# Ring of 28 weight units on memory shared by stages, with an earlier square sum of x and a bank of its own for the past's sums

### What does this kernel compute?

```python
z = rmsnorm(x, g_attn) @ w_in                      # D_MODEL 2048, one combined projection
gq, gk, gv, gr, ga1, fq, fk, fv, ff, gate_a, gate_b = split(z)
log_a = log_sigmoid(ga1 @ w_gla_a2 + b_gla_a) / 16 # decay of the gated linear attention
lf    = log_sigmoid(ff + b_fox_f)                  # decay of the forgetting attention
o_gla, state = gla(gq, gk, gv, log_a, state_gla)   # 4 heads, keys 128, values 256
o_fox = fox(fq, fk, fv, lf, pages of cache_k, cache_v, cache_lf)   # 8 heads of 128, 2 pages of 128 keys
merged = sigmoid(gate_a) * (norm(o_gla) * silu(gr) @ w_pa) + sigmoid(gate_b) * (o_fox @ w_pb)
x = x + merged @ w_o
x = x + (silu(h @ w_gate) * (h @ w_up)) @ w_down   # h = rmsnorm(x, g_ffn), D_FF 5632
y = rmsnorm(x, g_final)
```

### What was edited?

The ring gets 28 units. The 4 MB come from memory that stages now share: the past's keys and `fox_k` lie in the area of x, the past's values in the area of GLA's mix, the narrow weights and the small sums in the area of the turned tokens, `states` in the gates. So some loads are issued at other times, and some writers wait for the last reader of their area. The narrow projection, the square sum, the columns, the decays and the past's sums are hung at earlier units. The past's sums are turned in bank MIX instead of LEFT, so that the first turned tokens no longer wait for `past_read`. Four PSUM banks are zeroed by products with zeros on TensorE instead of a memset on VectorE.

```diff
-RING, QUAD = 20, 4
+RING, QUAD = 28, 4
-AT_NARROW, AT_SQUARES, AT_COLUMNS, AT_DECAY, AT_PAST = 5, 7, 10, 12, 19
+AT_NARROW, AT_SQUARES, AT_COLUMNS, AT_DECAY, AT_PAST = 2, 3, 8, 10, 17
...
-        area_k = sb("area_k", [P, PAGES * FH * DH])
-        area_v = sb("area_v", [P, PAGES * FH * DH])
+        o_fox = area_x[:, D:D + 2 * DV].rearrange("p (n c) -> p n c", n=2)
+        fox_k = area_x[:, 0:FH * T].rearrange("p (h t) -> p h t", h=FH)
+        keys_past = area_x[:, FH * T:FH * T + PAGES * FH * DH].rearrange("p (g h k) -> p g h k", g=PAGES, h=FH)
+        z_f, e_f, lf_prior, lf_sums = (area_t[0:FH, at:at + T] for at in (1288, 1552, 2872, 3136))
+        past_sums = area_t[0:FH, 3400:3400 + PAGES * PAGE]
+        values_past = area_d[:, 768:768 + PAGES * FH * DH].rearrange("p (g n) -> p g n", g=PAGES)
+        states = gates[:, 2:4, :].rearrange("p n (h v) -> p (n h) v", h=2)
...
# GpSimd
-            pool.dma_start(states[:, :, :], state_gla).then_inc(on["states_landed"], 16)
-            pool.wait_ge(on["za_done"], 1)
-            pool.wait_ge(on["lf_ready"], 1)
+            pool.wait_ge(on["x_summed"], 1)
             for g in range(PAGES):          # the past's keys
...
+            pool.wait_ge(on["lf_ready"], 1)
+            pool.dma_start(lfT, lf_rows[:, 0:MINE]).then_inc(on["lf_stored"], 16)
+            pool.wait_ge(on[f"bank_read_{J['gr'] % 2}"], READ["gr"])
+            pool.dma_start(states[:, :, :], state_gla).then_inc(on["states_landed"], 16)
+            pool.wait_ge(on["units_done"], GV_END + 1)
+            pool.memset(probs_own, 0.0).then_inc(on["probs_own_set"], 1)
             for g in range(PAGES):          # the past's values
...
# ScalarE
+                        if i == 0:
+                            act.wait_ge(on["fox_rows_ready"], 2)
                         act.wait_ge(on["tokens_turned"], i + 1)
...
+                        if job == "ga0":
+                            act.wait_ge(on["turns_done"], TURNS["fq"])
+                        if job == "ga1":
+                            act.wait_ge(on["gla_o_turned"], 1)
+                        if job == "gb0":
+                            act.wait_ge(on["state_sample_stored"], 16)
...
+                        if i == 0:
+                            act.wait_ge(on["k_own_ready"], 1)
                         act.activation(mix_f[:, 2 * i:2 * i + 2, :], bank3(LEFT + i % 2, 0, 2, 2 * P), ACT.Copy)
...
# VectorE
-                    dve.tensor_copy(fox_rows[:, SEQ:2 * SEQ], bank(LEFT, 0, SEQ, FH)).then_inc(on["past_read"], 1)
+                    dve.tensor_copy(fox_rows[:, SEQ:2 * SEQ], bank(MIX, 0, SEQ, FH)).then_inc(on["past_read"], 1)
+            dve.memset(zeros, 0.0).then_inc(on["zeros_set"], 1)
-            dve.memset(psum[:, 0:4, :], 0.0)
...
# TensorE
-                        last = turn(bank(LEFT, PAGE * g, PAGE, FH), lf_past[:, g, :])
+                        last = turn(bank(MIX, PAGE * g, PAGE, FH), lf_past[:, g, :])
...
                         if i >= 2:
                             pe.wait_ge(on["tokens_read"], i - 1)
                         else:
-                            pe.wait_ge(on["past_read"], 1)
+                            pe.wait_ge(on["z_a_ready"], 1)
...
                 if u == AT_QK:
                     pe.wait_ge(on["gla_qk_ready"], 1)
+                    pe.wait_ge(on["past_read"], 1)
...
+            pe.wait_ge(on["zeros_set"], 1)
+            for b in range(4):
+                add(bank(b), zeros[:, 0:P], zeros, start=True, stop=True)
             pe.wait_ge(on["banks_set"], 1)
```

More of the change, by code:

```diff
@@ L194 @@
 x_landed_0 x_landed_1 x_landed_2 x_landed_3 bank_read_0 bank_read_1 units_done y_first_ready y_stored pool_steps pages_landed
-rows_landed narrow_landed banks_set a2_landed ones_set restart_set strips_set states_landed index_ready lf_past_landed za_done
+rows_landed narrow_landed zeros_set banks_set a2_landed ones_set restart_set strips_set states_landed heads_set index_ready lf_past_landed za_done
 lf_ready keys_landed x_sum_done fox_rows_ready values_landed lf_stored probs_own_set state_end_ready state_prompt_stored
@@ L240, in hybrid_step @@
         hidden_tok = area_g[:, 3520:3520 + WIDE]
+        narrow = area_t[:, 0:KT * 32].rearrange("p (k c) -> p k c", k=KT)
+        a2 = area_t[:, 512:512 + GH * DK]
+        narrow_out = area_t[:, 1024:1024 + T]
+        z_f, e_f, lf_prior, lf_sums = (area_t[0:FH, at:at + T] for at in (1288, 1552, 2872, 3136))
+        past_sums = area_t[0:FH, 3400:3400 + PAGES * PAGE]
         x_tok = area_t[:, :].rearrange("p (s d) -> p s d", s=2)
@@ L247, in hybrid_step @@
         squared = area_t[:, 3200:3200 + WIDE]
-        squares = [area_d[:, n * 4 * T:(n + 1) * 4 * T] for n in range(3)] + [area_v[:, 0:4 * T]]
+        squares = [area_d[:, n * 4 * T:(n + 1) * 4 * T] for n in range(3)] + [area_t[:, 1816:1816 + 4 * T]]
         mean_x = squares[2][:, 0:T]
@@ L252, in hybrid_step @@
         mix_g = area_d[:, 0:KT * (P + ENDS)].rearrange("p (k c) -> p k c", k=KT)
[L253 to L266, removed]
+        probs_t = area_d[:, 0:2 * 2 * P].rearrange("p (s c) -> p s c", s=2)
+        probs_own = area_d[:, 512:512 + 2 * P].rearrange("p (g c) -> p g c", g=2)
+        values_past = area_d[:, 768:768 + PAGES * FH * DH].rearrange("p (g n) -> p g n", g=PAGES)
+        fox_k_own = area_d[:, 2816:2816 + FH * MINE].rearrange("p (h t) -> p h t", h=FH)
+        v_s = area_s[:, 0:DV]
+        v_tok = area_s[:, 0:WIDE]
         gla_k = area_s[:, :].rearrange("p (h t) -> p h t", h=GH)
@@ L273, in hybrid_step @@
         gates = sb("gates", [P, 4, WIDE])
+        zeros = gates[:, 0, :]
         restart = gates[:, 1, 0:T]
         gate_e = gates[:, 2, :]
[L276 to L281, removed]
+        states = gates[:, 2:4, :].rearrange("p n (h v) -> p (n h) v", h=2)
+        tok_q, tok_r = gates[:, 0, :], gates[:, 1, :]
+        o_gla = gates[:, 1, :].rearrange("p (n c) -> p n c", n=2)
         rstd_x = sb("rstd_x", [P, T])
@@ L293, in hybrid_step @@
         k_end = sb("k_end", [ENDS, SEQ])
+        fox_heads = k_end[0:FH, :]
         k_end_s = sb("k_end_s", [P, GH, NT])
@@ L399, in _ @@
                 pool.indirect_dma_start(keys_past[:, g, :, :].rearrange("p h k -> p (h k)"), None, cache_kT, at).then_inc(on["keys_landed"], 16)
-            pool.wait_ge(on["x_sum_done"], 1)
-            pool.wait_ge(on["fox_rows_ready"], 2)
+            pool.wait_ge(on["lf_ready"], 1)
[4 more added lines that the diff above has]
+            pool.memset(probs_own, 0.0).then_inc(on["probs_own_set"], 1)
             for g in range(PAGES):
@@ L404, in _ @@
                 pool.indirect_dma_start(values_past[:, g, :], None, cache_v, at).then_inc(on["values_landed"], 16)
-            pool.dma_start(lfT, lf_rows[:, 0:MINE]).then_inc(on["lf_stored"], 16)
-            pool.wait_ge(on["units_done"], GV_END + 1)
-            pool.memset(probs_own, 0.0).then_inc(on["probs_own_set"], 1)
             pool.wait_ge(on["state_end_ready"], 1)
@@ L480, in jobs @@
                     act.wait_ge(on["columns_ready"], 1)
-                    act.activation(tok[0:ROWS, 0, 0:SHORT], job_bank("gq", SHORT), ACT.Copy, scale=of_queries[0:ROWS]
+                    act.activation(tok_q[0:ROWS, 0:SHORT], job_bank("gq", SHORT), ACT.Copy, scale=of_queries[0:ROWS]
                                    ).then_inc(on["bank_read_0"], 1)
@@ L488, in jobs @@
                     act.wait_ge(on["turns_done"], 1)
-                    act.activation(tok[0:ROWS, 0, :], job_bank("fq"), ACT.Copy, scale=of_queries[0:ROWS]).then_inc(on["bank_read_0"], 1)
+                    act.activation(tok_q[0:ROWS], job_bank("fq"), ACT.Copy, scale=of_queries[0:ROWS]).then_inc(on["bank_read_0"], 1)
                 for n, job in enumerate(("ga0", "ga1", "gb0", "gb1")):
@@ L540, in gla @@
                     act.activation(v_s, bank(MIX, DV, DV), ACT.Copy, scale=of_samples).then_inc(on["v_s_ready"], 1)
-                    act.activation(o_tok[:, 0, :], bank(MIX, 0, DV), ACT.Square, accum_out=stat[:, 0:1])
+                    act.activation(o_gla[:, 0, :], bank(MIX, 0, DV), ACT.Square, accum_out=stat[:, 0:1])
                     act.activation(state_end[:, :], bank(RIGHT, 0, P), ACT.Copy).then_inc(on["state_end_ready"], 1)
@@ L544, in gla @@
                     act.wait_ge(on["gla_o_done"], 1)
-                    act.activation(o_tok[:, 1, :], bank(LEFT, 0, DV), ACT.Square, accum_out=stat[:, 1:2]).then_inc(on["gla_squared"], 1)
+                    act.activation(o_gla[:, 1, :], bank(LEFT, 0, DV), ACT.Square, accum_out=stat[:, 1:2]).then_inc(on["gla_squared"], 1)
                 if u == AT_GLA + 4:
@@ L550, in gla @@
                     act.wait_ge(on["gla_rstd_ready"], 1)
-                    act.activation(o_tok[:, 0, :], bank(MIX, 0, DV), ACT.Copy, scale=stat[:, 4:5])
-                    act.activation(o_tok[:, 1, :], bank(LEFT, 0, DV), ACT.Copy, scale=stat[:, 5:6]).then_inc(on["gla_o_ready"], 1)
```

(20 more changed lines are left out.)

### What did one profiled run look like?

How to read it: one execution, slowest core, us unless ns; L and a number is a source line. 1 busy time by engine, 2 the same in 40 slices (tenths; PEclk the granted TensorE clock), 3 DMA queues, 4 the chain that set the end, 5 groups by cost and what they waited for, 6 DMA issues and landing times.

```text
span 824.9 us, 7710 instructions; the slowest of 8 cores (795.7 to 824.9 us)
## 1 busy us (share of the span) xinstructions
PE 658.4 (80%) x3376; PEld 264.2 (32%) x3376; DVE 84.6 (10%) x162; ACT 56.0 (7%) x111; POOL 17.6 (2%) x36
## 2 busy tenths in 40 slices
PE   4888999999999999996767775766766666667766
PEld 3544665543556453331111111111111111112313
DVE  5161200020112300030000000000000000000001
ACT  2021200000010110000010000000000000000011
POOL 3011000000000000000000000000000000000000
PEclk9997888888899999999898999999999999988998
DMA  8999977779879999999999999999999999999993
GB/s 260 326 339 339 336 248 255 240 226 342 298 261 320 302 334 327 343 340 339 346 341 334 343 347 340 347 342 343 348 335 342 346 346 342 342 347 341 346 338 143
DMA packets 27784, 263.47 MB, mean 319 GB/s; under 512 B 3522, under 2 KB 3538, under 8 KB 6248
## 3 DMA queue, kind: packets, MB, share of 16 engines
q1 hardware_dynamic: 25876, 258.45, 92.5%
q0 software_dynamic: 1488, 4.02, 1.6%
q10 hardware_dynamic: 388, 0.50, 0.2%
HBM read 261.71 MB, written 1.25 MB: 319 GB/s over the span
## 4 chain that ended last, share of the span: by engine, by line
DMA 49%; PE 46%; DVE 2%; SPq 1%; issue 1%; ACT 1%; DVEq 0%
DMA weights<-in_w_shared 46%; PE banks L908 45%; DMA weights<-in_w_turn 4%; PE banks L911 1%; SPq L352 1%; SPq L355 0%; DVE area_d L634 0%; DVE area_d L668 0%; DVE area_d L689 0%; DVE area_d L631 0%; DVE area_d L701 0%; ACT area_d L467 0%; ACT area_t L593 0%; DVE area_v L634 0%; ACT area_t L474 0%
## 5 line engine op out<-in xcount | busy, mean ns | idle before, releaser
L908 PE MATMUL banks<-weights,area_g 128*40 128x512 f32 (+2 forms) x1808 | 407.0, 601 | 128.8 <-DMA weights<-in_w_shared 127.1
L908 PEld LDWEIGHTS banks<-weights,area_g 128*40 128x40 f32 (+1 forms) x1808 | 103.4, 123 | 382.4 <-issue 184.0
L908 PE MATMUL banks<-area_g,weights 128*128 128x264 f32 x384 | 99.8, 421 | 12.1 <-DMA weights<-in_w_turn 12.1
L908 PEld LDWEIGHTS banks<-area_g,weights 128*128 128x128 f32 x384 | 78.7, 208 | 35.8 <-issue 18.0
L908 PE MATMUL banks<-weights,area_t 128*40 128x512 f32 x128 | 33.5, 668 | 11.5 <-DMA weights<-in_w_shared 11.5
L783 DVE SCALAR_TENSOR_TENSOR area_g<-banks,stat,area_g 104x512 f32<-104x512 f32 (+1 forms) x6 | 4.2, 706 | 331.9 <-PE banks L908 331.9
L908 PEld LDWEIGHTS banks<-weights,area_t 128*40 128x40 f32 x128 | 7.9, 128 | 34.6 <-DMA weights<-in_w_shared 17.5
L908 PE MATMUL banks<-weights,area_d 128*32 128x256 f32 (+1 forms) x192 | 18.6, 406 | 0.0
L516 ACT ACTIVATE area_g<-banks,stat 104x512 f32<-104x512 f32 (+1 forms) x6 | 3.9, 652 | 198.2 <-PE banks L908 198.2
L639 DVE RECIPROCAL gates<-gates 104x512 f32<-104x512 f32 x5 | 16.8, 3353 | 0.2
L908 PE MATMUL banks<-area_d,area_t 128*128 128x256 f32 x64 | 16.0, 392 | 0.0
(11 more groups left out here) (212 smaller groups left out, 215.7 us busy)
## 6 DMA issues: line engine op xcount, KB each, us to landing
weights<-in_w_shared SPq DMA_DIRECT2D x73, 2048.0 KB, 26.7
weights<-in_w_shared SPq DMA_DIRECT2D x65, 1024.0 KB, 10.6
weights<-in_w_turn SPq DMA_DIRECT2D x30, 1024.0 KB, 10.8
area_x<-in_xT SPq DMA_DIRECT2D x4, 528.0 KB, 10.1
weights<-in_w_turn SPq DMA_DIRECT2D x4, 512.0 KB, 13.4
weights<-in_w_shared SPq DMA_DIRECT2D x2, 512.0 KB, 22.6
states<-in_state_gla POOLq DMA_DIRECT2D x1, 512.0 KB, 12.8
out_state_s<-states POOLq DMA_DIRECT2D x1, 512.0 KB, 4.3
```

The lines of the kernel that those rows point to most:

```text
L908: return pe.matmul(out, lhsT, rhs, start=start, stop=stop, skip_group_check=True)
```

### How fast was the old version?

| | before |
|---|---|
| time, median of 3 runs | 831.32 us (830.91 to 832.88) |
| profiled execution, its own time | 826.78 us |
| span of its slowest core (core 7) | 824.9 us |
| spans of all cores | 795.7 to 824.9 us |
| TensorE busy in core 7 | 658.4 us (80%) |
| VectorE / ScalarE / GpSimd busy | 84.6 / 56.0 / 17.6 us |
| read from memory | 261.71 MB |

### What did the forecast say?

TensorE was taken to bound the kernel until the ring was last full near 330 us, then the loads at 339 GB/s. 831.3 - 12.4 (ring) - 6.0 (wait) + 1.8 (first weights) = 814.7 us, between 806 and 822 us.

### What happened to the run time?

Faster: a run takes 2.2% less time than it did.

| | before | after |
|---|---|---|
| time, median of 10 runs each | 831.27 us | 812.16 us |
| lowest to highest | 826.69 to 834.12 us | 809.19 to 838.94 us |
| ratio, 95% interval | | 0.9781 (0.9729 to 0.9834) |
| profiled execution, its own time | 826.78 us | 808.71 us |
| span of its slowest core | 824.9 us (core 7) | 806.8 us (core 6) |

The median fell by 19.1 us. The two profiled executions need one fact: some pairs of cores (0 and 1, 2 and 3, and so on) run for about 160 us at a granted TensorE clock of 0.81, the others do not, and the slowest core is one with that stretch, so cores are compared here only with cores of the same clock. Before, six cores had it (all but 2 and 3), and after, four (4 to 7).

A forecast was written before the change was run, and what follows sets the result against it.

The forecast's parts named there:

- two limits that follow each other: TensorE sets the pace from 103 to 330 us with the ring full; from 370 us loads at 339 GB/s do.
- The ring, 12.4 us forecast: Where the ring was last full, near 330 us: 8 more units asked for, 4.2 MB at 339 GB/s, 12.4 us off.
- The wait of 6.0 us: Before the first tokens are turned: TensorE's wait for VectorE's read of the past's sums goes, worth 6.0 us.
- More bytes among the first weights: At the first weights' loads: keys (1 MB) come in, states (512 KB) leave; net 0.5 MB at roughly 300 GB/s costs 1.8 us.
- The clock, named only as a way to lose: TensorE from 185 to 330 us: granted clock 0.81 instead of 0.89 and 1.00 would add 8.4 and 14.1 us.
- The strongest rival: TensorE's clock at 0.81 from 185 to 330 us too, making 837.2 us; no chance of its own, slower overall 0.03.

The follow-up runs named there:

- the first four kernels of the experiments: Changed kernel with: ring back at 20, 796.54 us; first turnings waiting for past_read, 795.45 us; old unit numbers, 795.11 us; that wait and old numbers together, 820.76 us.

### Why was the prediction right in its time and wrong in a part of its sum?

The forecast was 814.7 us, and the kernel takes 812.16 us, down from 831.27 us. The main cause is the one named: two limits that follow each other, of which the change moves both. Up to about 330 us the ring was full for part of the time and TensorE set the pace, and behind that the loads set it, so the end is TensorE's time at the point where the ring was last full plus the loads still to be asked for. A mark just past that point is GpSimd's load of `final`. By the medians of the cores with the stretch of 0.81 (824.2 us before, 804.4 us after), TensorE reached it 7.9 us earlier, and 11.3 us were gained behind it. The part ahead is the work of two early edits, the small steps hung at earlier units and a first turning of tokens that no longer waits for the past's sums, and of the clock; the part behind is that of the ring.

**The ring, 12.4 us forecast.** The mechanism held. At the mark 160.4 MB were left to load before and 156.2 MB after (core 7), 4.2 MB less, as the sum had it. Behind the mark 11.3 us were gained by the medians, and 10.8 us in core 7 (480.3 us against 469.5 us). With the early edits taken back and the ring of 28 kept, core 7 ended 470.1 us behind it. On another chip, in cores with the same stretch and the same shared memory, 20 units left 477.5 and 483.1 us behind the mark, and 28 units 467.2 and 468.2 us. The 1.1 to 1.6 us that are missing from 12.4 us don't lie in the bytes. They are of the size by which cores differ: from the mark to the end it took 479.0 to 481.5 us before and 466.0 to 471.8 us after.

**The gain holds in full only for cores whose clock falls early.** The forecast took one core for all. The cores that kept the full clock took 795.7 and 797.0 us before and 790.1 to 795.0 us after, a gain of some 6 us (medians 796.4 and 790.5 us). With the ring back at 20 such cores took 789.3 to 793.9 us, with the early edits taken back and the ring of 28 kept 789.8 to 791.9 us. Either part alone brings them to the loads' own time, about 790 us, and the two don't add up. On another chip the changed kernel took 797.3 us against 803.8 us, a ratio of 0.9927 (0.9900 to 0.9954). There the stretch of 0.81 came in the changed kernel, too, but in its trace only behind 460 us, where the loads set the pace: two cores with it took 792.9 and 792.7 us, four cores without it 788.9 to 791.7 us. The forecast had read the stretch at 103 to 185 us from one trace and took it as given. That its number came out on this chip rests on the stretch coming early again, which nothing in the argument made sure.

**The wait of 6.0 us, put down to the edit of its semaphore.** The 6.0 us came, but the edit was not what brought them. With the wait put back in the changed kernel it lasted 1.1 us in the profiled core. With the old unit numbers instead, and the wait left out, it was 0. Only with both taken back did 5.9 us return. The two edits stand in for each other: one lets TensorE pass without the past's sums, the other makes them 6 to 7 us earlier. The forecast saw one of them.

**More bytes among the first weights, forecast to cost 1.8 us.** The sign was right. TensorE reached the point ahead of the first turning at 55.3 and 55.9 us before in the cores of full clock, and at 55.9 to 57.2 us after: 1.2 us later by the medians. In the cores with the stretch it was 2.4 us later, of which 1.3 to 1.9 us are an estimate for the 7 to 10 us that they now spend at 0.81 ahead of it. The wait that the profile names fell from 13.8 us to 2.3 us in core 7, but 9.8 us of it were the time ahead of the first product of all, in which TensorE now multiplies zeros. The keys' 1 MB come from GpSimd's queue and the weights from the sync engine's. The Trainium skill, "DMA: Bandwidth & Descriptors", section "Issuing engines are not separate DMA queues", says that such transfers run on the same 16 engines and interleave. The trace agrees: from 20 to 40 us, where GpSimd now loads the keys, core 7 moved 327 GB/s against 326 GB/s before, so the keys' bytes came in the place of others. How much of the 1.2 us is theirs isn't shown.

**The clock, named only as a way to lose.** It gave some 4 us that the sum doesn't have: from the first turning to the mark the cores with the stretch took 4.2 us less (3.5 us in core 7). In core 7 TensorE idled from 58 to 64 us before, ran at 0.50 (1.2 GHz) from 61 to 67 us, and then at 0.81 of the 2.4 GHz level until 234 us. After the change it didn't idle there, the stretch of 0.81 began at 49 us, and the full clock was back at 209 us. From these rows the half clock behind the first turning cost 1.5 us, and 162 us at 0.81 cost 30.4 us, where 152 us behind the first turning now cost 28.5 us, an estimate of 3.4 us together. The fear was that the stretch would grow. It kept its length of about 160 us and moved forward. The Trainium skill, "TensorE: Matmul & The Clock Gate", Part 1, describes a peak-current limit that takes a whole die to 13/16 of 2.4 GHz, which is 0.81, and holds it while the load lasts. The ratio is what the traces show. The rest they don't: in the kernel before, cores 0 and 1 had it from 70 to 232 us while cores 2 and 3 of the same die never had it, and it ended while TensorE stayed busy (66.00 of 66 us behind 234 us before, at full clock).

The sum thus had 16.6 us, and the medians of the cores gave 19.8 us: 3.7 us up to the first turning (4.2 us forecast), 4.2 us of the clock (none forecast) and 11.3 us behind the mark (12.4 us forecast), and medians don't add up exactly. The device time fell by 19.1 us. The forecast is near because the missing term is small and the two others came out a little below.

**The strongest rival, 837.2 us by a clock of 0.81 up to 330 us,** did not come about: in the traces of the result and of the first four kernels of the experiments the stretch ended by 237 us.

**What stays open.** On a chip where the kernel before took 829.2 us, the wait put back, the old unit numbers or the ring of 20, each alone, gave 795 to 797 us, while both early edits taken back gave 820.8 us, with a pair of cores of 812 us or more in each of 5 executions, against one of 13 without the idle time. So the idle time of 6 us seems to go with an early stretch there, but it is neither enough nor needed: cores 2 and 3 of the kernel before and four cores of the kernel with both edits taken back had the idle time and the half clock, and full clock behind it; in the result's own runs the stretch is there without the idle time; and on another chip it began at 20 us. What starts the stretch was not found, and the changed kernel itself was not run beside those three. Open, too, is which part of the shared memory's edits costs its 5.6 us (803.2 us against 797.6 us, medians of the cores below 812 us, with ring 20 and both early edits taken back). A part may be the past's values, 1 MB now loaded at 182 us instead of 64 us, and so at the end of the time in which a full ring leaves the DMA idle (0.91 of the DMA time from 103 to 185 us, 1.00 behind it). At 340 GB/s that is 3 us, and about 1 MB more was left at the mark than in the kernel before. The load itself was not moved back to test it.

### What carries over to other kernels?

Where a compute-bound stretch comes ahead of a load-bound one, a deeper ring and an earlier compute side are both worth their time at the last point where the ring was full, but only down to the time that the loads need alone: 20 units and 28 gave about the same 790 us where the clock stayed full. Before a gain is put down to the removal of a wait, look at when its releaser will be ready after the rest of the change. A wait that shrinks in the profile may only have been covered by new work: look at when the next step begins. Compare cores by where in the span their granted clock fell, and not by its mean: at 0.81 in the compute-bound part a core lost 14 to 28 us, in the load-bound part 4 us at most in the changed kernel's trace. The slowest core of eight is set by the worst pair, and a ratio from one chip (0.978) was not that of another (0.993).

### What did the runs show of the hardware?

- The clock of 0.81 comes in pairs of cores (0 and 1, 2 and 3, 4 and 5, 6 and 7), not by die, and each time that it ended within the span it had held for 158 to 163 us, whatever the kernel did in it. It began at 70 to 71 us in the kernel before, at 48 to 51 us after, at 74 us with both early edits taken back, and on another chip at 20 us in two kernels and otherwise from 355 us on, where TensorE idles between loads.
- A core with the stretch ahead of 234 us lost 28 us in the kernel before (824.2 us against 796.4 us, medians of 6 and 2 cores) and 14 us after (804.4 us against 790.5 us, 4 and 4). The deeper ring and the earlier work halve what the lost clock costs. With the stretch at 476 to 636 us a core's loads kept their 344 GB/s, and two such cores took 792.9 and 792.7 us against 788.9 to 791.7 us without it.
- The half clock (0.50, 1.2 GHz) followed each idle time of 3.6 to 6.0 us ahead of the first turning, in all 24 cores that had one, and none followed the idle time of 1.1 us with only the wait put back. In core 7 it lasted from 61 to 67 us, with TensorE at work again from 64 us on. It doesn't bring the 0.81 by itself. Core 2 of the kernel before had idled as long (6.0 us), and then:

```profile
72.00:234.00 162.00, 161.22 (x1010) 89.35 (x1009) 24.71 (x47) 16.64 (x40) 1.47 (x3) 1.00 0.98 324
```
